# A hybrid attention encoder on eight cores: 352 own tokens for each core in place of 384, with spans mirrored on half of the cores

## What was changed

Own tokens in use go from 384 to `TM` = 352: six cores give 2112 for the sample's 2048, two give 704 for the prompt's 512. Spans start at multiples of 64 tokens. Where a core's span is marked as mirrored, its tokens are numbered from the end of the sequence, so that the unused 32 tokens lie on the other side. Slots, tables and key blocks keep their sizes: keys and values are still made of three full own tiles. Queries, the early gates, all jobs, the buffers behind them, the residual and the output have 352 columns. Of the third query tile of each head 96 rows are used (`own_rows`): scores, masks, exponentials, sums, transposes and products of that tile are cut to 96 partitions or columns. The instructions keep their number and order on every engine, and so do the DMAs.

```diff
+TM = 352
-SAMPLE_STARTS, PROMPT_STARTS = (0, 3, 5, 8, 10, 13), (0, 1)
+SPANS = ([(T_SAMPLE, 0, False), (T_SAMPLE, 1344, True), (T_SAMPLE, 704, False), (T_SAMPLE, 640, True),
+          (T_SAMPLE, 1408, False), (T_SAMPLE, 0, True)] + [(T_PROMPT, 0, False), (T_PROMPT, 0, True)])
+def own_rows(i):
+    return min(P, TM - i * P)
...
-        "q": [q_block + (0,)], "z": [q_block + (0,)],
+        "q": [(True, 0, TM, 0)], "z": [(True, 0, TM, 0)],
...
-            sp.dma_start(q[half * HD:(half + 1) * HD, :].bitcast(F32), t["q"][q_row[0], part, q_rows, :]).then_inc(done, 16)
+            sp.dma_start(q[half * HD:(half + 1) * HD, 0:TM].bitcast(F32), t["q"][q_row[0], part, q_rows, :]).then_inc(done, 16)
...
-                rows = slice(i * P, (i + 1) * P)
+                r = own_rows(i)
+                rows = slice(i * P, i * P + r)
...
-                    last = pe.matmul(score[n % 2][:, b:b + 512], q_lo[s][:, rows], k[s][:, cols],
+                    last = pe.matmul(score[n % 2][0:r, b:b + 512], q_lo[s][:, rows], k[s][:, cols],
...
-                    last = pe.transpose(turn[gid % 2][:, m, :], prob[0][u % 3][:, at:at + P], const["ident"][:])
+                    last = pe.transpose(turn[gid % 2][:, m, 0:r], prob[0][u % 3][0:r, at:at + P], const["ident"][0:r, 0:r])
...
-                    last = pe.matmul(o_ps[:], v[u // OWN % 2][:, m, :], turned[u % 2][:, m, :], start=(m == 0),
+                    last = pe.matmul(o_ps[:, 0:r], v[u // OWN % 2][:, m, :], turned[u % 2][:, m, 0:r], start=(m == 0),
...
-            last = pe.matmul(out, stationary[s][:, k, :], moving[:, k, :], start=(x == 0), stop=(x == 3 * ks - 1))
+            last = pe.matmul(out, stationary[s][:, k, :], moving[:, k, 0:TM], start=(x == 0), stop=(x == 3 * ks - 1))
...
-                    last = pe.matmul(o_ps[u % n_o][:, 0:HD], turned[u % 2][:, n * P:(n + 1) * P], v[:, i + n, cols],
+                    last = pe.matmul(o_ps[u % n_o][0:r, 0:HD], turned[u % 2][:, n * P:n * P + r], v[:, i + n, cols],
...
-    o_of = [branch[:, n, :] for branch in o for n in range(4)]
+    o_of = [branch[:, n, 0:TM] for branch in o for n in range(4)]
...
-        m_hi = pool.sb("m_hi", [P, KD, TQ], F32R)
-        m_lo = pool.sb("m_lo", [P, KD, TQ], F32R)
+        m_hi = pool.sb("m_hi", [P, KD, TM], F32R)
+        m_lo = pool.sb("m_lo", [P, KD, TM], F32R)
...
-    total, first, mirrored = SPANS[core]
...
-    t["y"] = nc.dram_tensor("y", (KD, P, TQ), F32, kind="ExternalOutput").ap()
+    t["y"] = nc.dram_tensor("y", (KD, P, TM), F32, kind="ExternalOutput").ap()
```

More of the change, by code:

```diff
@@ L1649, in slots_of @@
 def slots_of(core):
-    n_sample = len(SAMPLE_STARTS)
-    total, first = (T_SAMPLE // P, SAMPLE_STARTS[core]) if core < n_sample else (T_PROMPT // P, PROMPT_STARTS[core - n_sample])
-    own = list(range(first, first + OWN))
-    inside = lambda n: n if 0 <= n < total else None
-    before, after = [inside(first - 2), inside(first - 1)], [inside(first + OWN), inside(first + OWN + 1)]
+    total, first, mirrored = SPANS[core]
+    block = lambda at: list(range(at, at + P)) if 0 <= at and at + P <= total else None
+    own = [block(first + n * P) for n in range(OWN)]
+    before, after = [block(first - 2 * P), block(first - P)], [block(first + TQ), block(first + TQ + P)]
     if before[1] is None:
-        before[1] = first + OWN
+        before[1] = after[0]
     if after[0] is None:
-        after[0] = first - 1
-    others = [n for n in range(total) if n not in own + before]
+        after[0] = before[1]
+    taken = {token for tile in own + before if tile for token in tile}
+    free = [token for token in range(total) if token not in taken]
+    others = [free[n:n + P] for n in range(0, len(free), P)]
     if before[0] is None and others:
@@ L1664, in slots_of @@
     rest = others + [None] * (REST - len(others))
-    return total, first, rest + before + own + after
+    tokens = np.array([tile or [-1] * P for tile in rest + before + own + after])
+    return total, np.where(tokens < 0, -1, total - 1 - tokens) if mirrored else tokens
 def core_tables(core):
-    total, first, slots = slots_of(core)
-    p = np.arange(P)
-    col, row = p % GRID_W, p // GRID_W
-    start = np.clip(col - KW // 2, 0, GRID_W - KW)
-    key_col = np.arange(GRID_W)
-    seen_col = (key_col[None, :] >= start[:, None]) & (key_col[None, :] < start[:, None] + KW)
-    rows = total * P // GRID_W
+    total, tokens = slots_of(core)
+    rows = total // GRID_W
     dist_a = np.full((P, OWN, KEYS_A * P), NEG, np.float32)
@@ L1739, in core_arrays @@
 def core_arrays(core, a):
-    total, first, slots = slots_of(core)
-    x = (a["x_sample"] if core < len(SAMPLE_STARTS) else a["x_prompt"])[0]
-    nothing = np.zeros((P, D), np.float32)
+    total, tokens = slots_of(core)
+    x = (a["x_sample"] if total == T_SAMPLE else a["x_prompt"])[0]
     out, bias_at = core_tables(core)
-    out["x"] = np.concatenate([nothing if n is None else x[n * P:(n + 1) * P] for n in slots])
-    out["x_own"] = x[first * P:first * P + TQ].T.reshape(KD, P, TQ)
+    tokens = tokens.reshape(-1)
+    out["x"] = np.where(tokens[:, None] < 0, np.float32(0), x[tokens])
+    own = tokens[(REST + 2) * P:(REST + 2) * P + TM]
+    out["x_own"] = x[own].T.reshape(KD, P, TM)
     seen = bias_at[..., 0] >= 0
```

162 lines of the change are left out of this document (84 added, 78 removed).

## The program it belongs to

```python
h = rms_norm(x, norm_g)
qa, ka, va, za, qb, kb, vb, zb, qc, kc, vc, zc, ga, gb, gc = split(h @ w_in)
# (A) 4 heads, differential: softmax(q0 k0 - slope*dist) - lam * softmax(q1 k1 - slope*dist), over all tokens
# (B) 8 heads, each token sees 8 x 16 neighbours on a grid 64 tokens wide, with a learned bias
# (C) 8 heads on 2 key heads, window of 128 tokens to each side, with a sink logit
ya = (oa * silu(za)) @ w_proj_a        # and yb, yc likewise
m = sigmoid(ga) * ya + sigmoid(gb) * yb + sigmoid(gc) * yc
x = x + m @ w_out
```

## Where the time went without the edit

| what | us |
|---|---|
| median of 3 runs | 875.91 |
| lowest and highest | 873.99, 878.13 |
| the profiled execution, its own time | 868.25 |
| span of its slowest core (first to last instruction) | 866.4 |
| spans of the 8 cores | 858.0 to 866.4 |

### Its profile

How to read it: one execution, slowest core, us unless ns; L and a number is a source line. 1 busy time by engine, 2 the same in 40 slices (tenths; PEclk the granted TensorE clock), 3 DMA queues, 4 the chain that set the end, 5 groups by cost and what they waited for, 6 DMA issues and landing times. The chain is left out here.

```text
span 866.4 us, 13169 instructions; the slowest of 8 cores (858.0 to 866.4 us)
## 1 busy us (share of the span) xinstructions
PE 810.6 (94%) x4906; PEld 765.5 (88%) x4906; DVE 484.4 (56%) x896; ACT 414.0 (48%) x794; POOL 304.4 (35%) x170
## 2 busy tenths in 40 slices
PE   5999999989999999997799999887999998999996
PEld 3788789989999999996698988877989997999986
DVE  3556522118878889973677776024535663936721
ACT  4534331035354456543566666255656558673420
POOL 4100041124354356553744344130013333556751
PEclk9999999999999999999999999999999999999998
DMA  6353334133443454659995480299936222324543
GB/s 196 115 171 123 109 98 143 40 92 106 141 150 110 145 157 143 181 188 250 267 231 119 91 192 33 63 278 247 247 96 193 73 71 74 110 84 125 163 132 119
DMA packets 64945, 122.72 MB, mean 142 GB/s; under 512 B 7281, under 2 KB 40305, under 8 KB 63474
## 3 DMA queue, kind: packets, MB, share of 16 engines
q1 hardware_dynamic: 61570, 109.82, 45.3%
q10 hardware_dynamic: 3312, 12.06, 4.7%
HBM read 96.49 MB, written 25.36 MB: 141 GB/s over the span
## 5 line engine op out<-in xcount | busy, mean ns | idle before, releaser
L1015 POOL TENSOR_TENSOR keep_turns<-keep_x,keep_turns 128x1024 fp32r<-128x1024 f32 (+1 forms) x43 | 89.8, 2090 | 170.1 <-ACT keep_turns L1008 170.1
L664 DVE RECIPROCAL qk_qk<-qk_qk 128x384 f32<-128x384 f32 (+3 forms) x47 | 113.4, 2413 | 19.6 <-ACT qk_qk L621 19.6
L502 POOL TENSOR_TENSOR early_lo<-keep_x,early_hi 128x1024 fp32r<-128x1024 f32 x25 | 60.0, 2399 | 76.5 <-ACT early_hi L498 76.5
L587 POOL TENSOR_TENSOR qk_qk_lo<-qk_qk,qk_qk_hi 128x384 fp32r<-128x384 f32 (+3 forms) x47 | 46.1, 980 | 80.8 <-ACT qk_qk_hi L629 80.8
L692 PE MATMUL qk_acc<-keep_turns,early_hi 128*128 128x416 f32 (+2 forms) x208 | 68.1, 327 | 3.7 <-PEq L135 3.7
L693 PE MATMUL qk_acc<-early_kv_lo,early_hi 128*128 128x416 f32 (+2 forms) x208 | 68.1, 327 | 0.0
L694 PE MATMUL qk_acc<-keep_turns,early_lo 128*128 128x416 f32 (+2 forms) x208 | 68.0, 327 | 0.0
L692 PE MATMUL qk_acc<-keep_q_hi,early_hi 128*128 128x384 f32 x200 | 67.1, 336 | 0.3 <-POOL early_lo L502 0.2
L693 PE MATMUL qk_acc<-keep_q_lo,early_hi 128*128 128x384 f32 x200 | 66.9, 334 | 0.0
L694 PE MATMUL qk_acc<-keep_q_hi,early_lo 128*128 128x384 f32 x200 | 66.9, 334 | 0.0
L805 POOL TENSOR_TENSOR aa_prob<-aa_prob,aa_stat 128x2048 f32<-128x2048 f32 x12 | 43.2, 3601 | 65.2 <-DVE aa_stat L856 65.2
(11 more groups left out here) (203 smaller groups left out, 2231.8 us busy)
## 6 DMA issues: line engine op xcount, KB each, us to landing
keep_x<-in_w_qk SPq DMA_DIRECT2D x25, 512.0 KB, 4.9
keep_turns<-q SPq DMA_DIRECT2D x92, 96.0 KB, 6.6
keep_turns<-k_a SPq DMA_DIRECT2D x16, 512.0 KB, 7.3
keep_x<-in_w_mrg ACTq DMA_DIRECT2D x15, 512.0 KB, 5.3
keep_x<-in_x SPq DMA_DIRECT2D x12, 512.0 KB, 3.8
keep_x<-in_w_mrg SPq DMA_DIRECT2D x12, 512.0 KB, 3.6
keep_near<-in_bias_b SPq DMA_DIRECT2D x15, 320.0 KB, 9.1
v_a<-val_v_out SPq DMA_DIRECT2D x16, 256.0 KB, 2.6
```

Of the source, the lines that this page charges most:

```text
L502: pool_e.tensor_tensor(w_lo[n % n_w], w_raw[n % 2], w_hi[n % n_w].bitcast(F32), ALU.subtract).then_inc(w_low, 1)
L587: pool_e.tensor_tensor(qk_lo[m % 2][:, 0:w], qk[m % 2][:, 0:w], qk_hi[m % 2][:, 0:w].bitcast(F32), ALU.subtract).then_inc(lo_ready, 1)
L664: dve.reciprocal(r[:, 0:w], r[:, 0:w]).then_inc(inv_ready, 1)
L1015: pool_e.tensor_tensor(w_lo[j % n][:, 0:ks, :], raw[j % n][:, 0:ks, :], w_hi[j % n][:, 0:ks, :].bitcast(F32), ALU.subtract).then_inc(w_low, 1)
```

## Timing with the edit

The edit saved 2.6% of the run time.

The changed kernel took 855.26 us (median of four runs, 851.52 to 891.69); the kernel before, on the same chip, 874.95 (four runs, 873.95 to 878.13). The ratio is 0.9743 (95% interval 0.9701 to 0.9784), 22.5 us less (18.9 to 26.2). Forecast: 855.9 us and a gain of 20.0.

A forecast was written before the change was run, and what follows sets the result against it. PE was taken to bound the kernel except at its end; 18.4 us (columns) + 3.6 (third tile) - 2.0 (grid) = 20.0 us off the 875.91 median gave 855.9 us, range 849 to 863 (0.63).

The forecast's parts named there:

- What bounds the kernel: Whole kernel up to its end: PE has no slack at its start-to-start pace, so fewer columns end sooner.
- The price of 352 columns: Matmuls moving own tokens: each saves 12.2 ns (11.2 to 13.3); 1512 count, giving 18.4 us.
- the line: PE's matmul pace: 0.417 ns per moving column plus some 13 ns fixed, drawn through 320 and 384 columns.
- Part 2(a): Grid and sliding products with values: 96 stationary columns save 28 ns each, 3.6 us in all, at least 0.
- Part 2(b): Differential attention's products and all transposes: stationary operand keeps 128 columns, so gain 0; bound 7.2 us.
- Part 3: Grid stage: bias tables do not shrink, so a faster PE waits longer; 2.0 us given back (0 to 3.4).
- Sum by stage: Expected shortening: query/key 5.0 us, sliding 4.5, differential attention 2.0, grid 1.4, merge 7.0.
- The end: After output job 1: loads, stores and adds set the time, still some 33 us; PE's saving there is worth nothing.
- The first: Differential attention, grid and sliding: the stages' chains hold the pace, 7.8 us of gain lost, 863.7 us; chance 0.15.
- The second: Products and transposes: the third tile gains everywhere, 7.2 us more, 848.7 us; chance 0.12.
- The third: Matmuls: 352 columns cost as much as 384, only 2.5 us remain, 873.4 us; chance 0.05.
- The fourth: Third tiles: partial tiles drain PE at 160 edges, some 160 ns each, costing 25.6 us, 881.5 us; chance 0.05.

The follow-up runs named there:

- spread_residual: Changed kernel with the residual's eight loads into dead sliding-output tiles, issued one by one behind every second job's weights: 848.55 us, ratio 0.9723 to the kernel before.
- columns_only: Kernel before with 352 columns in early gates, all jobs and merge, but 384 query columns and whole third tiles: 859.78 us, ratio 0.9894.
- wide_a_jobs: Changed kernel with the seven jobs of differential attention back at 384 columns: 863.43 us, no ratio given.
- early_residual: Changed kernel with the residual's eight loads into dead sliding-output tiles, issued together during the projections: 854.55 us, ratio 0.9744 to the kernel before.
- again: The changed kernel unaltered, run again on a second chip: 848.91 us against 867.78 for the kernel before, ratio 0.9754.

## Afterwards

### Why the prediction was right, and where not

*What bounds the kernel.* Shown in the sliding stage: 13.3 ns less in a matmul came back as time there, count times price. In the merge most of it did (on the cores that were granted the full clock throughout it 131.7 to 132.5 us before and 122.6 to 123.7 after; the matmuls say 9.6), less where the clock was lower.

*The price of 352 columns.* Too small: 12.2 ns taken, 13.3 to 13.7 measured, the upper bound. The 2 ns that 416 columns lie above the line (190 ns again in the new traces) do not come back at 352. On 1512 matmuls this term was 1.7 us short.

*Part 2(a), 96 stationary columns.* Right per product (85 ns, from the second or third of a group on), but the term multiplied it by all products. Eight groups of 0.24 us in grid and eight of 0.13 in sliding are 3.0 us, where the forecast had 3.6.

*Part 2(b), transposes.* Wrong, the step that failed in its mechanism: I put transposes and moving-side products together and gave both nothing, since "the stationary operand keeps 128 columns". The products gained next to nothing, 26 ns a group, 0.4 us in 16 groups; the transposes gained 2.5 us of the 7.2 that the bound had for both. A transpose of the probabilities loses rows on one side and 32 of the identity's columns on the other, and both sides are small in it. The rows quoted ahead held neither form and I had the bound, but the value should have been taken apart by form.

*Part 3, grid.* Of the expected -1.4 net the profiles show -1.3, -1.4 and -3.0 in the medians (81.1 to 79.8, 79.7, 78.1), and -3.9 with rows alone; single cores lie up to 8 us apart. The term of -2.0 is neither confirmed nor refuted. PE still waits for VectorE's copies there, but whether it waits longer is not shown: the median of the cores is 2.5 us before and 2.8, 4.0 and 2.7 in the three profiles after, and single cores have from 0.2 to 8.4.

*Sum by stage.* Query/key -2.8 to -3.7 (forecast -5.0), sliding -5.1 (-4.5), differential attention -2.9 to -3.9 (-2.0), merge with its end -4.6 to -7.1 (-7.0). With the true prices the sum is 20.0 + 1.7 - 0.6 + 2.5 + 0.4 = 24.0 us; measured were 22.5, 21.3 and 20.6 on three chips. Part of what is missing goes with time at a lower granted clock: with all of that taken off, which takes off too much, the query/key stage gained 4.3 to 4.9 us. So the forecast held terms that were too small by 4 us on balance, and losses for which it had no term, at the lower clock at least, took up 1.5 to 3.4 of them. That the 20.0 came so close, and 855.9 us closer still, is luck in part.

*The end.* As forecast: same path, PE off it, 32 us from output job 1 (forecast 33). `spread_residual` shows what that was worth: 4.3 us of PE's work hidden behind a chain of buffers.

*Rivals.* The first falls in the sliding stage with `columns_only`, and in differential attention with `wide_a_jobs`. The second was right in a third of its size (the transposes) and all but wrong for the products. The third falls with the pace of 160 ns. The fourth falls at 96 rows and holds at 64: with 64-row tiles the edges took more than half of the next 20 us.

### What to carry to other kernels

Where PE is bound and its pace is on a line, a cut in moving columns is worth count times columns times one cycle, and only the matmuls behind which nothing else sets the end count. Cost the small instructions form by form (which side of each shrinks: stationary columns, moving columns, rows), and look for where a partial tile starts to cost at its edges: 96 rows were free here, 64 in transposes and products were not. And a load moved off the end must be slipped in between the others on its queue: in one burst it cost on PE what it had saved.

### What the runs showed of the hardware

- Edges of partial tiles: nothing at 96 rows or columns; at 64 rows, or 64 columns on both sides, some 0.27 us for a group of transposes and 0.21 for one of products; nothing for scores with 64 stationary columns (above).
- A transpose of 96 rows by 96 columns is 27 ns faster than one of 128 by 128 within a group (82 against 109 ns); a product of 96 moving columns against 128 stationary ones stays at 112, but for the first of a group.
- A third value of the granted clock, between the two levels. On core 4 of the changed kernel's first profile, in the merge:

```profile
790.00:809.30 19.30, 19.30 (x110) 19.30 (x109) 12.97 (x18) 7.71 (x12) 13.50 (x10) 0.82 0.55 158
```

110 matmuls of 352 columns in 19.3 us are 175 ns each, against 159.7 at 1.00. Cores 4 and 5 spent some 105 us of that profile at 0.81, cores 6 and 7 some 59, and those of the other die 30 or less; in `again`, on another chip, the mean granted clocks were 0.975 to 0.988. The Trainium skill, "TensorE: Matmul & The Clock Gate", section "Seeing it yourself", says that a current limit takes a whole die to 13/16 of its clock once three of its cores run dense matmuls, and holds it while the load lasts. By that rule all eight cores here would run at 0.81 nearly throughout; the traces show the value itself, but for an eighth of the span on two cores and for less on the others, so for this kernel the measured clock decides, and it differs from chip to chip.
- A short wait of PE can cost more than itself: 3.8 us without work in `early_residual`, and then up to 3.4 us by the granted clock of 0.74 over 13 us.
